# Modulation vectors of a two-block transformer kernel: one PSUM bank per set of tiles, one fold per set, and seven tiles moved from the attention steps to the q, k, v projections

## The chip, the cores and the metric

The kernel runs on one core of one Trainium2 chip. Its time is the device time of one execution in microseconds (us). Three runs of the kernel before took 2194.78, 2196.0 and 2197.2 us, so the median is 2196.0 us. Everything is in float32.

The engines are TensorE (PE; its weight loads are listed as PEld), VectorE (DVE), ScalarE (ACT), GpSimd (POOL) and SyncE (SP), which issues the loads of weights.

## The reference, cut to what matters

Two blocks run one after the other on a sequence of 256 tokens with 1024 channels (the first block also has 256 context tokens). The first block has two layers. In each layer, six vectors of 1024 numbers shift, scale and gate the activations. They come from a matrix product with a single row, once for the latent condition and once for the context condition:

```
mod   = s_lat @ ada_w[layer] + ada_b[layer]      # ada_w: (2, 1024, 6144)
mod_c = s_ctx @ ada_w[layer] + ada_b[layer]
sh1, sc1, g1, sh2, sc2, g2 = split(mod, 6)
h = rms_norm(x) * norm1_g * (1 + sc1) + sh1
y = mixer(h)                      # layer 0: Fourier and gating; layer 1: q, k, v and attention
x = x + g1 * y
x = x + g2 * conv_ffn(rms_norm(x) * norm2_g * (1 + sc2) + sh2)
```

The second block has a token mixer with two kinds of attention and then 32 experts, whose weights (402 MB) are all read from memory.

## The kernel before

Activations lie transposed (channels on the partitions), so that a modulation number is a scalar of its partition. Weights are loaded by SP in tiles of 2 MB into three slots of `ring`. ACT casts each tile (line 1828, `hi`) and DVE subtracts (line 1141, `lo`), which gives two parts in a faster matmul format. TensorE takes three products of the parts per tile (lines 290 to 292, `mm3`). `rows` computes one output of 128 rows: 8 x 3 = 24 matmuls into one PSUM bank.

The modulation matrix is cut into 24 tiles of 512 columns (tiles 0 to 11 belong to layer 0, and 12 to 23 to layer 1). For tile m four steps are taken:

- SP loads 2 MB (`mod`, line 2271). From tile 4 on there is one slot (`SL_C`), so the load of tile m waits until TensorE has used tile m - 1.
- `mod_rows(m)` on TensorE (line 436): 8 matmuls of 32 x 512, seen as 16 in the trace, into a bank of its own. The stationary operand is 32 columns of `s2`, of which the first two hold the conditions and the rest are zero.
- `mod_copy(m)` on ACT (line 1835) or DVE (line 1147) copies the bank to `zb`.
- `mod_fold(m)` on TensorE (line 444): 4 matmuls, seen as 8, sum the four column groups and turn the row into columns, into a second bank. `mod_add(m)` on DVE (lines 1154 and 1161) adds the bias and, for scales, multiplies by the gain of the norm.

Each engine works through a list written out by hand, in order. `take` gives banks in rotation (8 banks, those in `held` skipped), and TensorE waits there until the last reader of the bank is done. The order of TensorE around the change is this:

- Layer 0, mixer: rows of f, tile 4, rows of u with fold 4, tile 5 and fold 5 among them, and so on up to tile 9 and its fold in the first rows of the output projection. Tile 10 stands ahead of `sum_tokens(1)`, and fold 10 between it and `spread_tokens(1, 0)`.
- `ffn(0)`: 11 pairs of output blocks; tiles 11 to 15 follow pairs 1, 3, 5, 7 and 9, and the fold comes one `rows` later.
- Tile 16 stands ahead of `sum_tokens(2)` and fold 16 behind it. `spread_tokens(q, n)` begins with n filler matmuls (`warm`, line 451).
- q, k, v: 16 groups of `rows` ("qk", g), for g < 8 with 256 columns and then with 512. Behind each comes `headsum` (line 655). ACT takes a root, and DVE a reciprocal (line 1374) and a product (line 1378), which frees the bank. Then come 8 groups ("vv", i, n) in which 24 matmuls give v.
- The first attention: 19 steps for 32 units (one head, 128 queries), two units a step. At step s TensorE multiplies queries and keys of step s (line 699), transposes the probabilities of step s - 2 (line 706) and multiplies with v those of step s - 3 (line 725). DVE adds the bias made by POOL and takes the row extreme (line 1403), then scales the units of step s - 1 (lines 1409 and 1411). ACT takes the exponential (line 2007) and copies the transposed tiles (line 2017). In steps 2, 4, 6 and 8 ACT and DVE also do a quarter of a weight tile (`hi` and `lo` of `W_O`). Tiles 17 to 23 follow the odd steps 1 to 13, with the fold at the end of the next step.

SP issues its loads in one list too. Tile 17 is issued ahead of the last six weight tiles (`W_QKV + 3` to `+ 8`), and tiles 18 to 23 behind them.

Of the kernel before, what the change touches and what calls it, by code (L numbers as in the profile page):

```python
# [16 lines left out]
P = 128  # L17
# [30 lines left out]
def build(nc, a, out):  # L48
# [50 lines left out]
    s2 = sb("s2", [P, KC, 32])  # L99
# [14 lines left out]
    s2flat = s2[:, :, :].rearrange("p k v -> p (k v)")  # L114
    g8b8, alphaI = s2flat[:, 0:16], s2flat[:, 128:256]
# [19 lines left out]
    s_mw = [sem(f"s_modw{i}") for i in range(4)]  # L135
    s_x = [sem("s_x0"), sem("s_x1")]
# [104 lines left out]
    MPREV = {3: 2, 1: 0, 4: 3, 5: 1}  # L241
# [186 lines left out]
    def pe(e):  # L428
        def mod_rows(m):
            pt = take(e, ("mod", m))  # L430
            i, n = mland[m]
            e.wait_ge(s_mw[i], n)
            wt = view(ring, SLOT * MPLACE[m], KC, 512)
            for h in range(2):
                for g in range(4):
                    ins = e.matmul(pt[32 * g:32 * g + 32, :], s2[:, 2 * g + h, :], wt[:, 2 * g + h, :],  # L436
                                   start=h == 0, stop=h == 1, skip_group_check=True)
            ins.then_inc(fullsem(("mod", m)))
# [95 lines left out]
        for c in range(4):  # L534
            rows(("u", c), 512, 1, c)
            if c == 0:
                mod_fold(4)
            if c == 1:
                mod_rows(5)
            if c == 2:  # L540
                mod_fold(5)
# [4 lines left out]
        for n in range(4):  # L546
# [4 lines left out]
            if n == 0:  # L551
                mod_fold(6)
# [3 lines left out]
        mod_fold(7)  # L556
# [9 lines left out]
        for g in range(4):  # L566
# [16 lines left out]
            if g == 2:  # L583
                mod_fold(8)
        mod_rows(9)
        for i in range(2):
            e.wait_ge(s_wlo, cum[4 + i])
            for c in range(4):
# [3 lines left out]
                if i == c == 0:  # L592
                    mod_fold(9)
# [3 lines left out]
        mod_fold(10)  # L597
        spread_tokens(1, 0)


        def ffn(l, T, q, mods_at):
            ready_h = lambda k: e.wait_ge(s_hlo, hz0[q] + (T // L) * (k + 1))
            due = None
            for i in range(FC // 2):
# [5 lines left out]
                else:  # L610
                    for name, (c, v) in zip(names, ((0, 0), (0, 1), (1, 0), (1, 1))):
                        rows(name, T, t, c, v)
                        if due is not None:
                            mod_fold(due)
                            due = None
                wlast[t] = filled(names[3])
                if i in mods_at:
                    due = mods_at[i]
                    mod_rows(due)
# [27 lines left out]
        mod_fold(16)  # L647
        spread_tokens(2, 0)
# [12 lines left out]
        for g in range(4, 16):  # L661
# [10 lines left out]
            headsum(g - 1)  # L672
            wlast[t] = filled(("qk", g))
        for i in range(2):
# [3 lines left out]
            for n in range(4):  # L678
# [4 lines left out]
                if i == n == 0:  # L683
                    headsum(15)
            wlast[t] = filled(("vv", i, 3))
# [3 lines left out]
        due = None  # L689
        for step in range(19):  # L690
# [38 lines left out]
            if due is not None:  # L729
                mod_fold(due)  # L730
                due = None
            if step % 2 and step < 14:
                due = 17 + step // 2
                mod_rows(due)
# [392 lines left out]
    def dve(e):  # L1127
# [15 lines left out]
        def mod_copy(m):  # L1143
            if m >= 3:
                e.wait_ge(*filled(("fold", MPREV.get(m, m - 2))))
            e.wait_ge(*filled(("mod", m)))
            e.tensor_copy(zb[MCOPY.get(m, m % 2)], bank(("mod", m))[:, :]).then_inc(freesem(("mod", m)), 1)
# [95 lines left out]
        mod_add(4)  # L1243
        lo(2)
        mod_copy(5)
        mod_add(5)
# [3 lines left out]
        for n in range(4):  # L1250
# [4 lines left out]
            if n == 0:  # L1255
                mod_add(6)
            if n == 2:
                mod_copy(7)
        mod_add(7)
# [13 lines left out]
        for g in range(4):  # L1273
# [14 lines left out]
            if g == 2:  # L1288
                mod_add(8)
# [3 lines left out]
        mod_copy(9)  # L1293
        mod_add(9)
# [8 lines left out]
        def add_mod(m):  # L1303
            def at(k):
                if k == 1:
                    mod_add(m)
            return at

        e.wait_ge(*emptied(("eo", KC - 1)))
        norm(1, add_mod(10))  # L1310


        def ffn(l, T, mods_at):
            ns = T // L
            due = None
            for i in range(FC // 2):
                lo(W_UP[l] + i + 1)
                for j in (2 * i, 2 * i + 1):
# [9 lines left out]
                    if due is not None:  # L1328
                        mod_add(due)
                        due = None  # L1330
# [8 lines left out]
                if i in mods_at:  # L1339
                    due = mods_at[i]  # L1340
                    if due % 2:
                        mod_copy(due)
# [18 lines left out]
        ffn(0, 512, {1: 11, 3: 12, 5: 13, 7: 14, 9: 15})  # L1361
        e.wait_ge(*emptied(("d", 0, KC - 1)))
        norm(2, add_mod(16))
# [16 lines left out]
        for g in range(4):  # L1380
            r = slice(NE * g, NE * g + NE)
# [1115 lines left out]
```

## Time and profile before

| | us |
|---|---|
| span of the profiled execution, first to last instruction | 2197.4 |
| median of three timed runs | 2196.0 |
| TensorE busy, share of the span | 2081.5, 95% |
| VectorE busy | 845.3, 38% |
| ScalarE busy | 585.1, 27% |
| GpSimd busy | 71.5, 3% |

The page gives no device time for the profiled execution beside its span. The span stands 1.4 us above the median of the runs, so what lies around it is within the spread of the runs (2.4 us).

"Busy" is the time in which an engine has an instruction in work. In a list of groups, each row is a line of the kernel with engine, operation, tiles, shapes and count, then the busy time and the mean of one, then the idle time just before its instructions and what ended it. In a timeline each row is a start, a duration and the instructions merged under it; in brackets stands idle time and what ended it.

### The profile page before, as it was taken

What the parts mean: (1) busy time and instruction counts of PE and PEld (TensorE: products, weight loads), DVE (VectorE), ACT (ScalarE), POOL (GpSimd) and SP (SyncE); (2) the same over time, 40 slices, a digit from 0 to 9 for tenths busy, and PEclk for the clock granted to TensorE, in tenths of its full rate; (3) what the DMA queues carried; (4) which work ended last, traced back from release to release, by engine and by line L of the source; (5) the groups of instructions that cost most, each with busy time, mean ns of one, the idle gap of its engine ahead of it and who ended that gap; (6) DMA issues with size and microseconds to landing.
All of it is one profiled execution on the core that took longest, in us unless ns stands there. A gap on an engine that the chain in (4) does not pass through costs nothing.

```text
span 2197.4 us, 27385 instructions
## 1 busy us (share of the span) xinstructions
PE 2081.5 (95%) x11614; PEld 1392.2 (63%) x11614; DVE 845.3 (38%) x1566; ACT 585.1 (27%) x1002; POOL 71.5 (3%) x119
## 2 busy tenths in 40 slices
PE   7999999999999899999998999999999989998997
PEld 4787887878787579999988843433333333433332
DVE  4355533453583757755466521211211111111112
ACT  4223322342332646534365210000000000000001
POOL 0000000000000320000041000000000000000000
PEclk9999999999999999999999999999999999999999
DMA  9543433422421664545534899999999999999997
GB/s 368 200 151 115 153 115 122 160 80 95 176 77 51 227 219 152 175 161 187 181 108 152 330 371 398 427 427 429 428 427 428 428 428 428 427 427 428 428 409 299
DMA packets 164819, 592.88 MB, mean 270 GB/s; under 512 B 9138, under 2 KB 83890, under 8 KB 139348
## 3 DMA queue, kind: packets, MB, share of 16 engines
q1 hardware_dynamic: 163028, 589.68, 68.1%
q8 instruction: 94, 1.54, 0.3%
q10 hardware_dynamic: 1664, 1.39, 0.3%
q14 instruction: 33, 0.27, 0.0%
HBM read 590.00 MB, written 1.05 MB: 269 GB/s over the span
## 4 chain that ended last, share of the span: by engine, by line
PE 78%; DMA 14%; DVE 3%; ACT 2%; issue 1%; SPq 1%; ACTq 0%; DVEq 0%
PE ps L1007 23%; PE ps L290 14%; PE ps L291 14%; PE ps L292 14%; DMA ring<-in_w_up_dram 11%; DMA ring<-in_ada_w_dram 3%; PE ps L956 3%; PE ps L975 2%; PE ps L436 2%; DVE wr L1141 2%; ACT big L2128 1%; PE ps L1032 1%; PE ps L444 1%; PE ps L655 1%; PE ps L451 0%
## 5 line engine op out<-in xcount | busy, mean ns | idle before, releaser
L1007 PE MATMUL ps<-ring,big 128*64 128x512 f32 x3008 | 683.4, 606 | 57.7 <-DMA ring<-in_w_up_dram 37.0
L1007 PEld LDWEIGHTS ps<-ring,big 128*64 128x64 f32 x3008 | 245.1, 139 | 466.0 <-issue 458.8
L290 PE MATMUL ps<-h_hi,wr 128*128 128x512 f32 (+1 forms) x960 | 336.9, 351 | 2.2 <-DVE big L1378 0.9
L1141 DVE TENSOR_TENSOR wr<-ring,wr 128x1024 fp32r<-128x1024 f32 (+1 forms) x248 | 286.8, 1212 | 134.6 <-ACT wr L1828 134.5
L291 PE MATMUL ps<-h_lo,wr 128*128 128x512 f32 (+1 forms) x960 | 330.4, 344 | 0.0
L292 PE MATMUL ps<-h_hi,wr 128*128 128x512 f32 (+1 forms) x960 | 330.2, 344 | 0.0
L1828 ACT CAST wr<-ring 128x1024 fp32r<-128x1024 f32 (+1 forms) x248 | 239.2, 1032 | 115.8 <-PE ps L292 93.2
L290 PEld LDWEIGHTS ps<-h_hi,wr 128*128 128x128 f32 x960 | 182.3, 190 | 36.5 <-issue 9.6
L291 PEld LDWEIGHTS ps<-h_lo,wr 128*128 128x128 f32 x960 | 182.4, 190 | 22.0 <-issue 1.4
L292 PEld LDWEIGHTS ps<-h_hi,wr 128*128 128x128 f32 x960 | 182.2, 190 | 21.5
L2128 ACT ACTIVATE big<-ps,s 128x128 f32<-128x128 f32 x64 | 24.0, 456 | 357.5 <-PE ps L956 357.5
L1652 DVE TENSOR_SCALAR hT<-ps 128x512 f32<-128x512 f32 x32 | 20.6, 686 | 243.9 <-PE ps L1032 243.9
L1665 DVE TENSOR_SCALAR hT<-ps 128x512 f32<-128x512 f32 x32 | 22.0, 688 | 222.3 <-PE ps L1032 222.3
L290 PE MATMUL ps<-x_hi,wr 128*128 128x256 f32 x352 | 103.2, 293 | 3.5 <-DVE wr L1141 2.2
L291 PE MATMUL ps<-x_lo,wr 128*128 128x256 f32 x352 | 100.3, 285 | 0.0
L292 PE MATMUL ps<-x_hi,wr 128*128 128x256 f32 x352 | 100.3, 285 | 0.0
L1679 DVE COPY xT<-ps 128x512 f32<-128x512 f32 x16 | 11.1, 692 | 217.8 <-PE ps L1007 217.8
L2141 ACT ACTIVATE hT<-hT 128x512 f32<-128x512 f32 x32 | 19.6, 630 | 256.3 <-DVE hT L1652 256.3
L290 PEld LDWEIGHTS ps<-x_hi,wr 128*128 128x128 f32 x352 | 68.1, 194 | 8.7 <-issue 4.7
L291 PE MATMUL ps<-f_lo,wr 128*128 128x512 f32 x176 | 68.8, 391 | 0.0
L291 PEld LDWEIGHTS ps<-x_lo,wr 128*128 128x128 f32 x352 | 68.2, 194 | 0.0
L292 PEld LDWEIGHTS ps<-x_hi,wr 128*128 128x128 f32 x352 | 68.1, 193 | 0.0
(343 smaller groups left out, 2628.1 us busy)
## 6 DMA issues: line engine op xcount, KB each, us to landing
ring<-in_w_gate_dram SPq DMA_DIRECT2D x62, 2048.0 KB, 22.2
ring<-in_w_up_dram SPq DMA_DIRECT2D x59, 2048.0 KB, 18.3
ring<-in_w_down_dram SPq DMA_DIRECT2D x57, 2048.0 KB, 22.1
ring<-in_ada_w_dram SPq DMA_DIRECT2D x24, 2048.0 KB, 11.3
ring<-in_ffn_w_up_dram SPq DMA_DIRECT2D x44, 1024.0 KB, 7.6
ring<-in_ffn_w_down_dram SPq DMA_DIRECT2D x16, 1408.0 KB, 6.2
ring<-in_w_in_dram SPq DMA_DIRECT2D x9, 2048.0 KB, 7.9
ring<-in_odd_w_qkv_dram SPq DMA_DIRECT2D x6, 2048.0 KB, 7.9
```

The lines of the kernel that those rows point to most:

```text
L290: e.matmul(o, l[0], r[0], start=first, stop=False)
L291: e.matmul(o, l[0], r[1], start=False, stop=False)
L292: return e.matmul(o, l[1], r[0], start=False, stop=last)
L436: ins = e.matmul(pt[32 * g:32 * g + 32, :], s2[:, 2 * g + h, :], wt[:, 2 * g + h, :], start=h == 0, stop=h == 1, skip_group_check=True)
L444: ins = e.matmul(pt[:, 2 * c:2 * c + 2], zb[MCOPY.get(m, m % 2)][:, P * c:P * c + P], konst[:, 528:530], start=True, stop=True)
L956: ins = e.matmul(pt[:, P * c:P * c + P], yN[:, n, P * (4 * hf + c):P * (4 * hf + c) + P], Sx[turn_of(b)][:, 0, n, :], start=n == 0, stop=n ...
L975: ins = e.matmul(ps[2 * q + n][:, :], SgT[turn_of(b)][:, P * q:P * q + P], ySB[turn_of(b)][:, n, :], start=b == 0, stop=False, skip_group_ ...
L1007: ins = e.matmul(pts[hf][HALF[z], :], lhs[:, k, HALF[z]], wt, start=k == 0, stop=False, skip_group_check=True)
L1141: e.tensor_tensor(wr[:, x], ring[:, x], h.bitcast(F32), SUB).then_inc(s_wlo, 1)
L1665: e.tensor_scalar(u, bank(("u", b, hf))[:, :], 7.0, -7.0, MIN, MAX).then_inc(freesem(("u", b, hf)), 1)
L1828: e.copy(wr[:, o], ring[:, SLOT * (t % 3) + 1024 * p:SLOT * (t % 3) + min(1024 * p + 1024, width[t])]).then_inc(s_whi, 1)
L2128: ins = e.activation(XT[turn_of(b)][:, 4 + c, :], bank(("xt", b, 1))[:, P * c:P * c + P], ACT.Identity, bias=g8b8[:, 12 + c:13 + c], scale ...
```

## The change

Tiles 4 to 23 are put in three sets, 4 to 9, 10 to 15 and 16 to 23. All tiles of a set accumulate in one PSUM bank, which is held from the first tile to the last. `s2` gets a layout in which the two condition columns stand at 14 and 15 of each 32, so that a window shifted by 2j columns puts tile j of a set in rows 2j and 2j + 1, and adds zeros to the other rows. Each set has one copy (`set_copy`, on DVE), one fold (`set_fold`, 4 matmuls with 2n columns on the moving side, n tiles, and an output in pairs of columns) and one addition (`set_add`). The copies of ACT go for tiles 4 and up. Ahead of `spread_tokens(1)` and `(2)` there is no fold, and two filler matmuls take its place. Tiles 17 to 21 move behind q, k groups 6, 8, 10, 12 and 14, tiles 22 and 23 behind v groups (0, 0) and (0, 2), with the fold of the set behind v group (1, 2). SP issues the loads 18 to 23 among the q, k, v tiles. The fold uses `sel` in place of a constant, so its eight small DVE instructions move from behind the q, k, v stretch to the first mixer.

```diff
+    MSETS = ((4, 10), (10, 16), (16, 24))
+    MSET = {m: i for i, (m0, m1) in enumerate(MSETS) for m in range(m0, m1)}
+    MQK = {6: 17, 8: 18, 10: 19, 12: 20, 14: 21}
+    MVV = {(0, 0): 22, (0, 2): 23}
...
         def mod_rows(m):
-            pt = take(e, ("mod", m))
+            m0, m1 = MSETS[MSET[m]] if m in MSET else (m, m + 1)
+            j = m - m0
+            name = ("mods", MSET[m]) if m in MSET else ("mod", m)
+            if j == 0:
+                take(e, name, hold=m in MSET, by=(s_mrows, m1 - 4) if m in MSET else None)
+            pt = bank(name)
...
-                    ins = e.matmul(pt[32 * g:32 * g + 32, :], s2[:, 2 * g + h, :], wt[:, 2 * g + h, :],
-                                   start=h == 0, stop=h == 1, skip_group_check=True)
+                    at = 32 * (2 * g + h) + 14 - 2 * j
+                    ins = e.matmul(pt[32 * g:32 * g + 32, :], s2[:, at:at + 32], wt[:, 2 * g + h, :],
+                                   start=h == j == 0, stop=h == 1 and m == m1 - 1, skip_group_check=True)
...
+        def set_fold(i):
+            n = MSETS[i][1] - MSETS[i][0]
+            pt = take(e, ("folds", i))
+            e.wait_ge(*emptied(("mods", i)))
...
+            to = pt[:, 0:8 * n].rearrange("p (j c v) -> p c j v", c=4, v=2)
+            for c in range(4):
+                ins = e.matmul(to[:, c], zb[0][:, P * c:P * c + P], sel[:, 0:2 * n], start=True, stop=True)
...
         mod_rows(16)
         sum_tokens(2)
-        mod_fold(16)
-        spread_tokens(2, 0)
+        spread_tokens(2, 2)
...
             rows(("qk", g), L if g < 8 else 512, t, g % 4)
             headsum(g - 1)
+            if g in MQK:
+                mod_rows(MQK[g])
...
+                if (i, n) in MVV:
+                    mod_rows(MVV[i, n])
+                if (i, n) == (1, 2):
+                    set_fold(2)
...
-            if due is not None:
-                mod_fold(due)
-                due = None
-            if step % 2 and step < 14:
-                due = 17 + step // 2
-                mod_rows(due)
...
         mod(17)
-        for i in range(6):
-            w(W_QKV + i + 3)
-        for m in range(18, 24):
-            mod(m)
+        w(W_QKV + 3)
+        mod(18)
+        w(W_QKV + 4)
+        mod(19)
+        mod(20)
+        w(W_QKV + 5)
+        mod(21)
+        mod(22)
+        w(W_QKV + 6)
+        mod(23)
+        w(W_QKV + 7)
+        w(W_QKV + 8)
```

## Rows read from the trace of the kernel before

**Rows 1.** Page, busy time, share of the span and instructions of each engine.

```profile
PE 2081.5 (95%) x11614; PEld 1392.2 (63%) x11614; DVE 845.3 (38%) x1566; ACT 585.1 (27%) x1002; POOL 71.5 (3%) x119
```

**Rows 2.** Windows: engine busy, granted clock, DMA share, GB/s; projections, attention, experts.

```profile
602.00:712.00 110.00, 109.05 (x508) 88.64 (x509) 67.45 (x56) 33.66 (x50) 0.01 (x1) 1.00 0.19 67
712.00:793.00 81.00, 71.89 (x619) 43.05 (x618) 53.14 (x148) 51.34 (x117) 22.96 (x37) 0.98 0.72 246
...
1377.00:2135.00 758.00, 701.69 (x3216) 298.68 (x3214) 132.01 (x320) 55.42 (x122) 3.52 (x12) 0.98 1.00 426
```

**Rows 3.** Chain that ended last, start and duration in us, attention stretch.

```profile
715.69 9.46 DMA ring<-in_ada_w_dram
...
728.59 7.64 DMA ring<-in_ada_w_dram
```

**Rows 4.** Groups by line and form, attention stretch, 711 to 797 us.

```profile
L436 PE MATMUL ps<-ring,s 128*32 128x512 f32 x112 | 14.8, 648 | 7.7 <-DMA ring<-in_ada_w_dram 7.7
...
L444 PE MATMUL ps<-konst,zz 128*128 128x2 f32 x56 | 7.3, 252 | 0.0
```

**Rows 5.** Timeline of DVE, attention steps 3, 8, 9 and 15.

```profile
723.28 0.69 DVE L1403 CUSTOM_DVE_ANT_0 at<-ps,hT 128x512 f32<-128x512 f32 x1
...
750.34 0.69 DVE L1403 CUSTOM_DVE_ANT_0 at<-ps,hT 128x512 f32<-128x512 f32 x1 [2.19 <-PE ps L699]
...
751.76 0.98 DVE L1411 TENSOR_SCALAR at<-at,sm 128x512 f32<-128x512 f32 x1
...
752.85 0.49 DVE L1411 TENSOR_SCALAR at<-at,sm 128x512 f32<-128x512 f32 x1
...
754.52 1.23 DVE L1141 TENSOR_TENSOR wr<-ring,wr 128x1024 fp32r<-128x1024 f32 x1 [0.91 <-ACT wr L1828]
755.67 0.68 DVE L1403 CUSTOM_DVE_ANT_0 at<-ps,hT 128x512 f32<-128x512 f32 x1
...
758.57 0.42 DVE L1415 TENSOR_TENSOR o_lo<-ps,o_hi 128x256 fp32r<-128x256 f32 x1
...
784.95 0.69 DVE L1403 CUSTOM_DVE_ANT_0 at<-ps,hT 128x512 f32<-128x512 f32 x1 [1.02 <-PE ps L699]
```

**Rows 6.** Timeline of PE, attention step 10.

```profile
758.96 1.13 PE L699 MATMUL ps<-big 64*128 64x512 f32 x4
760.02 1.09 PE L706 MATMUL ps<-konst,at 128*128 128x128 f32 x8
761.04 1.09 PE L725 MATMUL ps<-ring,big 128*64 128x128 f32 x16
762.06 1.05 PE L444 MATMUL ps<-konst,zz 128*128 128x2 f32 x8
```

**Rows 7.** Timeline of ACT, end of each of the four rows of v, layer 0.

```profile
94.49 0.60 ACT L1897 ACTIVATE big<-ps 128x512 f32<-128x512 f32 x1 [1.25 <-PE ps L292]
100.84 0.60 ACT L1897 ACTIVATE big<-ps 128x512 f32<-128x512 f32 x1 [5.76 <-PE ps L292]
106.28 0.60 ACT L1897 ACTIVATE big<-ps 128x512 f32<-128x512 f32 x1 [4.84 <-PE ps L292]
113.85 0.60 ACT L1897 ACTIVATE big<-ps 128x512 f32<-128x512 f32 x1 [6.97 <-PE ps L292]
```

**Rows 8.** Timeline of PE, fold 10 between `sum_tokens` and `spread_tokens`.

```profile
192.65 1.32 PE L444 MATMUL ps<-konst,zz 128*128 128x2 f32 x8
```

**Rows 9.** Timelines of DVE and of PE, q groups.

```profile
606.55 0.48 DVE L1378 SCALAR_TENSOR_TENSOR big<-ps,sm,wk 128x256 f32<-128x256 f32 x1
...
609.97 0.39 PE L290 MATMUL ps<-h_hi,wr 128*128 128x256 f32 x1 [0.95 <-DVE big L1378]
```

**Rows 10.** DMA issues by line: count, KB each, median us from issue to landing.

```profile
ring<-in_w_gate_dram SPq DMA_DIRECT2D x62, 2048.0 KB, 22.2
...
ring<-in_ada_w_dram SPq DMA_DIRECT2D x24, 2048.0 KB, 11.3
```

**Rows 11.** Timeline of SP, first load of expert weights; its waits, 1140 to 1300 us.

```profile
1191.98 0.58 SPq L2350 DMA_DIRECT2D ring<-in_w_gate_dram  x1
...
SPq L2350 <- PE ps L292: 33.8, 3, 15.2
```

More of the change, by code:

```diff
@@ L596, in pe @@
         sum_tokens(1)
-        mod_fold(10)
-        spread_tokens(1, 0)
+        spread_tokens(1, 2)
         def ffn(l, T, q, mods_at):
@@ L1141, in lo, with set_copy, set_add @@
                 e.tensor_tensor(wr[:, x], ring[:, x], h.bitcast(F32), SUB).then_inc(s_wlo, 1)
[L1143 to L1147, printed above, removed]
+        def set_copy(i):
+            e.wait_ge(*filled(("mods", i)))
+            e.tensor_copy(zb[0], bank(("mods", i))[:, :]).then_inc(freesem(("mods", i)), 1)
+        def set_add(i):
+            m0, m1 = MSETS[i]
+            for l in range(2):
+                a0, a1 = max(m0, 12 * l), min(m1, 12 * l + 12)
+                if a0 < a1:
+                    m3 = mods[l][:, :].rearrange("p (c v) -> p c v", v=2)
+                    n, c0 = 4 * (a1 - a0), 4 * (a0 - 12 * l)
+                    ab = col("adab", 48 * l + c0, n).unsqueeze(2).to_broadcast([P, n, 2])
+                    e.wait_ge(*filled(("folds", i)))
+                    ins = e.tensor_tensor(m3[:, c0:c0 + n, :], bank(("folds", i))[:, 8 * (a0 - m0):8 * (a1 - m0)].rearrange(
+                        "p (c v) -> p c v", v=2), ab, ADD)
+            ins.then_inc(freesem(("folds", i)), 1)
+            l, n = (0, 1) if i == 0 else (1, i - 1)
+            c0 = 8 + 24 * n
+            m3 = mods[l][:, :].rearrange("p (c v) -> p c v", v=2)
+            g = col(("n1", "n2")[n], 8 * l, 8).unsqueeze(2).to_broadcast([P, 8, 2])
+            o = amuls[l][:, 16 * n:16 * n + 16].rearrange("p (c v) -> p c v", v=2)
+            e.wait_ge(*emptied(("folds", i)))
+            amul_at[l, n, 0] = amul_at[l, n, 1] = mark(e.scalar_tensor_tensor(o, m3[:, c0:c0 + 8, :], 1.0, g, ADD, MULT))
         def mod_add(m):
@@ L1242, in dve @@
             e.tensor_copy(fT[:, c, :], bank(("f", c))[:, :]).then_inc(freesem(("f", c)), 1)
-        mod_add(4)
+        for g in range(4):
+            r = slice(NE * g, NE * g + NE)
+            e.tensor_copy(sel[r, :], ident[r, NE * g:NE * g + NE]).then_inc(s_sel4, 1)
+            e.tensor_scalar(mod32[r, :], konst[r, 530:531], float(-NE * g), None, ADD).then_inc(s_sel4, 1)
         lo(2)
-        mod_copy(5)
-        mod_add(5)
         lo(3)
@@ L1379, in dve @@
         lo(W_QKV + 5)
-        for g in range(4):
-            r = slice(NE * g, NE * g + NE)
-            e.tensor_copy(sel[r, :], ident[r, NE * g:NE * g + NE]).then_inc(s_sel4, 1)
-            e.tensor_scalar(mod32[r, :], konst[r, 530:531], float(-NE * g), None, ADD).then_inc(s_sel4, 1)
+        set_copy(2)
+        set_add(2)
         def divide(u, w, n):
@@ L1885, in act @@
             hi(1, k, k + 1)
-        mod_copy(4)
         hi(2)
@@ L2017, in act @@
                     e.copy(turned_[u % 8], bank(("T", u))[:, :]).then_inc(freesem(("T", u)), 1)
-            if step % 2 and step < 14:
-                mod_copy(17 + step // 2)
             if step in (2, 4, 6, 8):
                 hi(W_O, step // 2 - 1, step // 2)
-        for m in (22, 23):
-            e.wait_ge(*filled(("fold", m)))
+        e.wait_ge(*filled(("folds", 2)))
         for i in range(4):
```

106 lines of the change are left out of this document (38 added, 68 removed).

## The prediction

> **What bounds the kernel now.** I read the page first, then the windows by stage, the chain in order of time, and the timelines of the engines where the change acts. TensorE is busy for 95% of the span [rows 1], so its list is what the end hangs on, until the experts. In the q, k, v window it is busy for 109.05 of 110.00 us, in the attention window for 71.89 of 81.00 us [rows 2]. In the attention stretch the chain runs through the loads of the modulation matrix: the load of tile 18 stands in it for 9.46 us, the next for 7.64, and four more follow in this manner [rows 3]. TensorE itself lies idle for 7.7 us of it on these loads [rows 4]. From 1377 us on the DMA share is 1.00 at 426 GB/s [rows 2], so the experts are bound by their loads. The first such load is issued at 1191.98 us, and the waits of SP for these loads around that point are for TensorE's rows [rows 11]. What is saved ahead of that point therefore brings the whole expert stage forward by as much.
>
> **Folds within TensorE's rows.** Each run of `rows` of v takes as long as from one ACT row to the next: 5.44 us when nothing stands between (100.84 to 106.28), 6.35 with fold 6 (94.49 to 100.84), 7.57 with the modulation rows of tile 7 (106.28 to 113.85) [rows 7]. So a fold costs 0.91 us of TensorE there, and the rows of a tile 2.13. Of 20 folds that go, 11 stand in such a stream (tiles 4 to 9 and 11 to 15). Two set folds take the places of folds 9 and 15. With the same four stationary loads I price a set fold as a fold, 0.91. Net 9 x 0.91 = 8.2 us less. The moving side grows from 2 to 12 or 16 columns in pairs; bounds for it: nothing more (the weight load sets the pace), or once more the whole fold, 0.91 for each of three, 2.7 in all. I take nothing, as the 2-column fold and the 128-column transposes [rows 6] both last about 1 us for 8 instructions.
>
> The Trainium skill speaks against this part: by PSUM — Partial Sum Buffer, section Specifications (TRN2), an output pattern that is not contiguous slows matmuls significantly. By the row the sum loses nothing, and by that rule taken as a doubling (my estimate) it would be 2.7 us smaller. No row of the kernel before has such an output from a fold.
>
> The copies and additions that go from ACT and DVE lie beside TensorE's rows and are worth nothing there: each engine is busy for a third to two thirds of a window [rows 2]. The same holds for the eight small instructions for `sel`, which move to a place where DVE waits for TensorE.
>
> **Folds 10 and 16.** Fold 10 takes 1.32 us and ends just as the scaled diagonal for `spread_tokens` is ready [rows 8]. Two filler matmuls take the place. I take 0; ends: -0.6 (the filler is shorter and the diagonal was waiting) and +0.5 (the filler ends later than the diagonal).
>
> **q, k, v: what is added.** Seven tiles of modulation rows come into a stretch in which TensorE is full. Behind a `headsum`, which is a plain matmul like them, I count the bare busy time, 14.8 / 7 = 2.1 us less the overlap of neighbours, 1.87 (six tiles); the one at v group (0, 2) costs the 2.13 of [rows 7]. That is 11.2 + 2.1 = 13.3 us; ends 13.0 and 14.9 (all at 2.13). The set fold adds 0.9.
>
> A held bank leaves seven in rotation. Now group 6 of q waits 0.95 us until DVE frees the bank of group 3 [rows 9]. With seven, group 4 waits for the bank of group 0 and group 5 for that of group 2, which DVE frees at 606.55 + 0.48 - 0.02 = 607.0. TensorE then does 24 matmuls of 0.12 us, 2.9, and a `headsum`, 0.6, and starts group 6 at about 610.4 in place of 609.97, with no wait there. That costs 0.45 us. In the k and v groups and in the feed-forward network a bank comes round after seven groups of 5.4 us, and DVE frees it within one or two. Ends: 0 and 1.4 (both waits in full).
>
> Loads: a load can be issued once the rows of the tile before are done. Tile 18 is then wanted after q group 7 and k group 8, 2.9 + 5.4 plus two `headsum`, 9.3 us later, tiles 19 to 22 after 11 to 13 us and tile 23 after 10.9. In the attention they took 7.6 to 9.5 us [rows 3], so none is late; at the median of 11.3 [rows 10] tile 18 would be 2.0 late and tile 23 0.4. I take 0, and 2.4 as the upper end. The weight tiles behind them in SP's list are wanted a tile later than they are issued, so they have time.
>
> Sum for this stretch: 13.3 + 0.9 + 0.4 = 14.6 us longer.
>
> **Attention: what is removed and what is late next.** From the 64 multiplications, transposes and products nothing goes. What goes is TensorE's seven modulation rows (14.8 us), seven folds (7.3) and the idle 7.7 [rows 4]. That is more than is gained, as DVE and ACT are late next. A step costs DVE 2.91 us: from 750.34 two row extremes, then two scales, the last from 752.85 to about 753.25. With the part of the output (0.42 at 758.57, every odd step from 5) it is 3.32. In the steps with a weight quarter (2, 4, 6, 8) DVE waits for the cast of ACT and goes on at +5.33 (750.34 to 755.67) [rows 5]. TensorE needs 1.06 + 1.02 + 1.02 = 3.10 for a step without modulation [rows 6].
>
> Step 3 starts at 723.28 and is fed by nothing that changes; step 15 starts at 784.95 [rows 5], so the twelve steps take 61.67 us now. Bound by DVE: steps 3, 10, 12 and 14 at 2.91 are 11.6, steps 4, 6 and 8 at 5.33 are 16.0, steps 5, 7, 9, 11 and 13 at 3.32 are 16.6, sum 44.2. In steps 10 to 14 TensorE needs 15.5 where DVE needs 15.4, so I add 0.3. Saved: 61.7 - 44.5 = 17.2 us. What follows step 15 is unchanged.
>
> **Sum.** -8.2 + 0 + 14.6 - 17.2 = -10.8 us. The profiled execution spans 2197.4 us, which becomes 2186.6; the median of the runs, 2196.0, becomes 2185.2.
>
> **Rivals.**
>
> 1. *Both scales of a step are held up by POOL.* Of the two scales in a step one takes 0.98 us and one 0.49 [rows 5]. The slow one runs while POOL makes the bias of a later unit. If in denser steps both fall on POOL's work, each of 12 steps costs 0.49 more, 5.9 us: 2191.1. Against it: POOL starts off the row extreme of the same step, whatever TensorE does, so its place in the step stays. The Trainium skill has the mechanism (SBUF — State Buffer, section SBUF: two separate sides: VectorE in a mode with two ports and GpSimd lock each other out for an instruction); the 0.98 against 0.49 agrees with it.
> 2. *TensorE alone bounds the attention.* If DVE and ACT can run ahead, the twelve steps cost 12 x 3.10 = 37.2, saved 24.5, in all -18.1: 2177.9. Against it: in step 8 DVE's wait of 0.91 for ACT's cast has nothing to do with TensorE [rows 5].
> 3. *The experts do not follow.* If the stream of expert loads had a start of its own, nothing would be seen of what is saved: 2196. For it: DMA share 1.00 from 1377 on [rows 2]. Against it: the waits of [rows 11].
> 4. *Slower: the modulation loads arrive late in q, k, v.* The place is the wait of TensorE ahead of tiles 18 to 23. If a load took as long as the expert ones do in a full queue, 22.2 us [rows 10], the six would be late by 12.9, four times 9.6 and 11.3 us, 62.6 in all: 2196 - 10.8 + 62.6 = 2248. It decides against the change once the six are late by 1.8 us on average, that is at some 14 us a load. For it: weight tiles are now between them in the one queue. Against it: the DMA share in that window is 0.19 [rows 2], and the seven tiles add 14.7 MB to 110 us.
>
> **How the numbers follow.** Forecast 0.77, rival 1 0.08, rival 2 0.06, rival 3 0.05, rival 4 0.04. The forecast's own ends are 2182 and 2190 (rows of a tile +1.6, loads +2.4, filler and banks +-1, folds +2.7, not all at once). The range for 8 in 10 reaches part of the way to rivals 1 and 2: 2179 to 2191. A measurement tells this kernel from no change at about 0.2%, 4.4 us, so at 2191.6. Faster: the forecast, rivals 1 and 2, 0.91. Same: rival 3 and a little of the rest, 0.05. Slower: rival 4, 0.04.
>
> **What would show it.** In the profile of the changed kernel: the first attention some 64 us from its first to its last matmul, in place of 81; DVE steps of 5.33 and of 2.9 to 3.3 us with no wait for TensorE in the first half; 7 x 16 modulation matmuls between 615 and 700 us with no DMA wait; the q, k, v stretch 14 to 15 us longer; the four runs of v rows 5.44 us apart but for tile 7; a set fold of about 1 us. The first expert load about 10.8 us earlier, and the steady stage as long as before. The prediction is wrong if TensorE waits for `in_ada_w_dram` between q, k groups, if the attention keeps its length, or if the first expert load comes earlier and the end does not.

## The result, and the profile after

| | before | changed |
|---|---|---|
| median of timed runs, us | 2196.9 (17 runs) | 2191.7 (17 runs) |
| ratio, 95% interval | | 0.9975, 0.9969 to 0.9981 |
| mean of all timed runs of the study, us | 2196.7 (91 runs) | 2191.3 (28 runs) |
| span of the profiled execution, us | 2197.4 | 2186.6 |
| the profiled execution's own time, us | about 2199.0 (span + 1.6) | 2188.25 |

The kernel is 5.4 us faster by the means (standard error 0.4), 0.25% by the ratio. Where both are given, an execution of the kernel before takes 1.55 to 1.72 us longer than its span (one of the changed kernel 1.62 to 2.21). So the profiled execution before took about 2199.0, and what lies around the span is not nothing, as I had taken it from the three runs shown. The forecast was 10.8. The span of the profiled execution is the forecast one to a tenth, 2186.6, and that is a coincidence, as the stages show. All means below are over all timed runs of a kernel, with their standard error. The kernels were timed in several groups of runs, each beside runs of the kernel before; the means of the kernel before in these groups lie between 2196.1 and 2197.1, so a difference between kernels of two groups can carry up to 1 us of that.

Busy time on the page of the changed kernel (the row that answers to [rows 1]):

```profile
PE 2064.8 (94%) x11486; PEld 1375.3 (63%) x11486; DVE 842.1 (39%) x1544; ACT 577.6 (26%) x988; POOL 72.1 (3%) x119
```

TensorE is busy for 16.7 us less. Windows by stage of the changed kernel (busy us of PE, PEld, DVE, ACT, POOL, then granted clock, DMA share, GB/s), for projections, attention and experts as in [rows 2]:

```profile
593.30:719.90 126.60, 125.78 (x627) 93.52 (x626) 68.11 (x51) 33.76 (x49) 0.00 (x0) 0.98 0.45 159
719.90:785.00 65.10, 54.87 (x466) 35.23 (x466) 51.92 (x140) 47.73 (x111) 22.94 (x37) 0.97 0.35 111
1373.00:2131.00 758.00, 698.34 (x3216) 298.60 (x3214) 131.72 (x320) 55.44 (x122) 3.52 (x12) 0.98 1.00 426
```

The DMA work has moved from the attention (share 0.72 to 0.35) into q, k, v (0.19 to 0.45). The expert stage is as it was.

**Folds in streams.** Ends of the four rows of v on ACT (timeline, start and duration in us):

```profile
92.91 0.60 ACT L1906 ACTIVATE big<-ps 128x512 f32<-128x512 f32 x1 [3.18 <-PE ps L296]
98.34 0.60 ACT L1906 ACTIVATE big<-ps 128x512 f32<-128x512 f32 x1 [4.84 <-PE ps L296]
103.78 0.60 ACT L1906 ACTIVATE big<-ps 128x512 f32<-128x512 f32 x1 [4.84 <-PE ps L296]
111.34 0.60 ACT L1906 ACTIVATE big<-ps 128x512 f32<-128x512 f32 x1 [6.96 <-PE ps L296]
```

The distance of 6.35 us with fold 6 in it [rows 7] is 5.43 now. The first `headsum` of the changed kernel, and below it that of the kernel before:

```profile
590.65 1.19 PE L670 MATMUL ps<-part,konst 128*128 128x256 f32 x4 [2.71 <-DVE wr L1155]
```

```profile
599.01 2.97 PE L655 MATMUL ps<-part,konst 128*128 128x256 f32 x6 [2.72 <-DVE wr L1141]
```

That is 8.4 us earlier, for 8.2 forecast.

**q, k, v.** TensorE timeline of the changed kernel, q and k groups (L670 is `headsum`, L447 the rows of a tile, L294 the first matmul of q group 4):

```profile
592.28 1.19 PE L670 MATMUL ps<-part,konst 128*128 128x256 f32 x2 [0.44 <-ACT part L1977]
594.22 0.58 PE L294 MATMUL ps<-h_hi,wr 128*128 128x256 f32 x1 [0.75 <-DVE big L1396]
...
625.20 1.02 PE L670 MATMUL ps<-part,konst 128*128 128x512 f32 x2
631.55 1.02 PE L670 MATMUL ps<-part,konst 128*128 128x512 f32 x2
632.50 1.92 PE L447 MATMUL ps<-ring,s 128*32 128x512 f32 x16
639.96 1.02 PE L670 MATMUL ps<-part,konst 128*128 128x512 f32 x2
...
713.55 0.96 PE L462 MATMUL ps<-sel,zz 128*128 128x16 f32 x8
```

A k group takes 6.35 us from `headsum` to `headsum`, with the rows of a tile 8.41: 2.06 for a tile, where I had 1.87. No row of L447 waits for a load. In the first lines TensorE waits for ACT and for the bank that DVE has yet to free. The set fold takes 0.96 us, for 0.91 forecast. From the first to the last `headsum` it is 85.6 us (kernel before 74.1), from there to the first S 43.8 (38.65), together 16.6 us more, for 14.6 forecast.

**Attention.** From the first product of queries and keys (called S below) to the last part of the output, in the changed kernel:

```profile
720.02 2.85 PE L719 MATMUL ps<-big 64*128 64x512 f32 x12
...
783.10 0.37 ACT L2014 CAST o_hi<-ps 128x256 fp32r<-128x256 f32 x1 [1.28 <-PE ps L745]
```

And in the kernel before:

```profile
711.79 1.99 PE L699 MATMUL ps<-big 64*128 64x512 f32 x8
...
792.69 0.37 ACT L2011 CAST o_hi<-ps 128x256 fp32r<-128x256 f32 x1 [1.27 <-PE ps L725]
```

It is 63.1 us, before 80.9. Groups by line and form from 719 to 786 us (last column: what TensorE waited for ahead of them):

```profile
L726 PE MATMUL ps<-konst,at 128*128 128x128 f32 x128 | 18.9, 282 | 8.5 <-DVE at L1426 8.5
L745 PE MATMUL ps<-ring,big 128*64 128x128 f32 x256 | 18.2, 288 | 0.3 <-ACT ring L2020 0.3
L719 PE MATMUL ps<-big 64*128 64x512 f32 x64 | 18.1, 652 | 1.3 <-issue 1.3
```

Both lines of [rows 4] are gone, and TensorE waits 8.5 us for DVE, where it waited 7.7 for the loads. The row extremes that open steps 4 to 8 on DVE:

```profile
731.49 0.68 DVE L1418 CUSTOM_DVE_ANT_0 at<-ps,hT 128x512 f32<-128x512 f32 x1
...
734.38 0.68 DVE L1418 CUSTOM_DVE_ANT_0 at<-ps,hT 128x512 f32<-128x512 f32 x1
...
739.70 0.68 DVE L1418 CUSTOM_DVE_ANT_0 at<-ps,hT 128x512 f32<-128x512 f32 x1
...
742.93 0.68 DVE L1418 CUSTOM_DVE_ANT_0 at<-ps,hT 128x512 f32<-128x512 f32 x1
...
748.25 0.68 DVE L1418 CUSTOM_DVE_ANT_0 at<-ps,hT 128x512 f32<-128x512 f32 x1
```

They stand 2.89, 5.32, 3.23 and 5.32 us apart, the pitches of the forecast (2.91, 5.33, 3.32) with no wait for TensorE.

**Behind the attention**, where nothing was changed, it is 1403.5 us to the end of the span, in the kernel before 1404.7. This makes the span look right: -8.4 + 16.6 - 17.8 - 1.2 = -10.8. The 1.2 is not of the change: in three traces of each kernel (below) that rest is 1404.7, 1401.9 and 1403.8 us before, 1403.5, 1405.6 and 1405.4 after.

### The profile page after: what moved, and what is told of

The parts are those of the page before. It is cut to its first block, busy times and chain, and to the rows that moved or that the text cites. A ratio compares the mean times of both kernels' runs of the same rounds, so it can differ in the third digit from the quotient of the medians.

```text
span 2186.6 us, 27036 instructions
## 1 busy us (share of the span) xinstructions
PE 2064.8 (94%) x11486; PEld 1375.3 (63%) x11486; DVE 842.1 (39%) x1544; ACT 577.6 (26%) x988; POOL 72.1 (3%) x119
## 4 chain that ended last, share of the span: by engine, by line
PE 77%; DMA 13%; DVE 4%; ACT 3%; issue 2%; SPq 0%; ACTq 0%; POOL 0%; DVEq 0%; POOLq 0%
PE ps L1021 22%; PE ps L294 14%; PE ps L295 14%; PE ps L296 14%; DMA ring<-in_w_up_dram 11%; PE ps L970 3%; PE ps L989 2%; DVE wr L1155 2%; PE ps L447 2%; ACT big L2128 1%; DMA ring<-in_even_w_in_dram 1%; DMA ring<-in_w_down_dram 1%; ACT wr L1838 1%; PE ps L1046 1%; PE ps L476 1%
## 5 line engine op out<-in xcount | busy, mean ns | idle before, releaser
L294 PE MATMUL ps<-h_hi,wr 128*128 128x512 f32 (+1 forms) x960 | 336.3, 350 | 2.8 <-DVE zz L1160 0.9
L294 PEld LDWEIGHTS ps<-h_hi,wr 128*128 128x128 f32 x960 | 183.0, 191 | 41.0 <-issue 14.5
L294 PE MATMUL ps<-x_hi,wr 128*128 128x256 f32 x352 | 103.0, 293 | 3.5 <-DVE wr L1155 2.2
L294 PEld LDWEIGHTS ps<-x_hi,wr 128*128 128x128 f32 x352 | 68.1, 193 | 8.4 <-issue 4.4
## 6 DMA issues: line engine op xcount, KB each, us to landing
ring<-in_w_up_dram SPq DMA_DIRECT2D x59, 2048.0 KB, 18.3
```

Of the source, the lines that this page charges most:

```text
L294: e.matmul(o, l[0], r[0], start=first, stop=False)
```

## The experiments

**The same two kernels once more.** No edit.

> The changed kernel unaltered, for a second trace and more runs. In the first comparison its profiled execution spans 2186.6 us, 10.8 less than the profiled one of before (2197.4), as the sum of the prediction says, but its runs have a median of 2191.7 against 2196.9, 5.2 less. Theory A (the two profiled executions stood at the fast and the slow end of their kernels): the second trace spans 2188 to 2192 us, the stage up to the first expert load ends some 8 to 11 us earlier than before in both, and the rest of the difference lies in the granted clock of TensorE, which the executions share out by chance. Theory B (something in the changed kernel itself is late in most executions, and was not in the profiled one): the second trace shows one stage, q, k, v or the attention, longer by 3 us or more than in the first.

Measured: 2191.86 us (11 runs), ratio 0.9976 (0.9967 to 0.9985), span 2188.7, inside theory A's 2188 to 2192; q, k, v and the attention are as long as in the first trace, so theory B falls.

> The kernel before unaltered, for a second trace. Theory A: it spans 2193 to 2197 us, less than the first trace of before (2197.4), with the same stages to within 2 us in sum and fewer stretches at the lower clock. Theory B: it spans 2197 us like the first.

Measured: 2196.94 us (11 runs), ratio 0.9999 (0.9990 to 1.0009), span 2197.8. That is theory B's span and not theory A's 2193 to 2197: both traces of the kernel before lie above the mean of its runs. The first profiled execution of the kernel before stands 2.3 us above the mean of its runs, that of the changed one 3.0 below. Windows of the two traces of the changed kernel show one reason; first trace:

```profile
810.00:813.40 3.40, 3.40 (x9) 2.22 (x9) 0.78 (x4) 0.18 (x1) 0.00 (x0) 0.51 1.10 354
813.40:816.80 3.40, 3.40 (x20) 2.57 (x19) 3.21 (x9) 1.93 (x4) 0.00 (x0) 0.99 0.12 36
```

Second trace, the same stretch:

```profile
810.10:816.90 6.80, 6.80 (x18) 4.68 (x19) 2.44 (x8) 1.18 (x4) 0.00 (x0) 0.50 0.57 184
```

Right behind the norm after the attention, a pause of TensorE, the granted clock is 0.5 (the lower level, 1.2 GHz) for 3.4 us in the one and for 6.8 us in the other; at 1158 us it is the same. TensorE is busy throughout in both (3.40 of 3.40 us, 6.80 of 6.80). One kernel thus spans 2186.6 or 2188.7.

**The folds alone.** Sets 0 and 1 as changed, tiles 16 to 23 one by one as before:

```diff
-MSETS = ((4, 10), (10, 16), (16, 24))
+MSETS = ((4, 10), (10, 16))
 # and the rows, folds, copies, loads of 16 to 23 where the kernel before has them
```

> Sets 0 and 1 (tiles 4 to 15) as in the changed kernel; tiles 16 to 23 as in the kernel before, each with its own bank, copy, fold and addition, 17 to 23 in the attention steps, and their loads behind the q, k, v tiles. By the prediction's terms this has the 8.2 us of the folds in the streams and none of the move (14.6 longer, 17.2 shorter, 2.6 in all): 8.2 us faster than before, 2.6 slower than the changed kernel. If the move is what costs time in most executions, it is as fast as the changed kernel (5 us under before) or faster. If the folds are worth less than 0.91 us each, it is 3 to 5 us under before and slower than the changed kernel.

Measured: 2189.41 us (6 runs), ratio 0.9966 (0.9954 to 0.9978). This is the expectation's second case, as fast as the changed kernel or faster. The same kernel once more:

> The kernel with sets 0 and 1 as changed and tiles 16 to 23 one by one as before, once more, since the verdict on the moved tiles rests on its six timed runs: they had a mean of 2189.3 at a mean granted clock of 0.9867, the changed kernel 2191.3 at 0.9845 (28 runs). If the changed kernel does run at a lower clock (theory C in a new form: its TensorE pauses more often for DVE and in the q groups, and the clock falls more often for it), this one is again at 0.986 or more, and at 2188.5 to 2190. If that was chance (theory A, scatter alone), clock 0.9845 and 2190 to 2193.

Measured: 2190.47 us (6 runs), mean 2189.7, ratio 0.9967 (0.9954 to 0.9980), granted clock 0.986; the twelve runs have a mean of 2189.5 +- 0.7 at a granted clock of 0.9863 +- 0.0005, the changed kernel 2191.3 +- 0.4 at 0.9845 +- 0.0003. The folds bring 7.2 +- 0.7 us, and what the forecast took for a gain of 2.6, the move of the seven tiles, costs 1.8 +- 0.8. That is little over two standard errors, and the intervals of the two ratios overlap. In the traces the end of the attention stands 1.7 us earlier with the tiles moved (783.1 against 784.8), so some 3.5 us of the timed runs are not to be found in the traces up to that end. Behind it the two traces of this kernel take 1402.5 and 1403.1 us, the three of the changed kernel 1403.5, 1405.6 and 1405.4: 2.0 more on average, with the clock low for 3.4 or 6.8 us at 810 and at 1158 where this kernel has at most 3.4. But the kernel before scatters there by 2.8 us, so the traces suggest a place for part of the 3.5 and do not show it.

**What the tiles cost where they are.** The changed kernel without the rows and loads of tiles 17 to 23:

```diff
-            if g in MQK:
-                mod_rows(MQK[g])
...
-                if (i, n) in MVV:
-                    mod_rows(MVV[i, n])
 # and mod(17) to mod(23) in SP's list
```

> The changed kernel with the modulation rows and the loads of tiles 17 to 23 left out (so the last seven tiles of the modulation are missing from the output; tile 16, the set fold and everything behind it stay). The timed runs of the changed kernel have a mean of 2191.3, those of the kernel with tiles 16 to 23 as before 2189.3, where the traces put the changed one 1.7 ahead at the end of the attention. Theory B (the attention of the kernel before is shorter in its timed runs than in its traces, the rows in q, k, v cost what the trace says): six tiles at 2.06 and one at 2.13 go, 14.5, so 2176.8; the kernel with the tiles in the attention is then 12.5 above it, where the traces say 16.2. Theory C (the seven tiles cost more in the q, k, v groups of a timed run than in the trace, 18 us by the difference): 2173.

Measured: 2177.51 us (5 runs), mean 2176.9 +- 1.3, 14.4 +- 1.3 below the changed kernel, ratio 0.9910, at theory B's number. TensorE's groups in its attention have the same wait for DVE (8.7 us), and its granted clock is the lowest of all, 0.9836. Its trace has something that no trace of the changed kernel has. Windows of its attention and of three stretches in it:

```profile
706.80:771.30 64.50, 55.42 (x450) 35.35 (x449) 51.57 (x139) 47.27 (x109) 22.95 (x37) 0.92 0.32 104
712.60:716.01 3.41, 3.41 (x12) 1.45 (x10) 3.26 (x9) 2.33 (x6) 2.31 (x4) 0.50 0.36 135
729.67:733.08 3.41, 3.41 (x22) 2.66 (x24) 2.94 (x9) 2.94 (x8) 1.32 (x2) 0.50 0.00 0
746.74:750.15 3.41, 3.41 (x22) 2.68 (x24) 2.96 (x9) 2.78 (x7) 1.33 (x2) 0.50 0.00 0
```

The instructions of this attention are those of the changed kernel, but the clock is low three times, each time behind a pause of TensorE of 1.8 to 2.7 us (once in the traces of the changed kernel), and it takes 64.5 us, 1.4 more. In the traces q, k, v and the attention are together 12.5 us shorter, where timed runs have 14.4.

**What the loads cost where they were.** The kernel of the folds alone, without the loads of tiles 18 to 23:

```diff
-        for m in range(18, 24):
-            mod(m)
```

> Tiles 16 to 23 one by one as before, but the loads of tiles 18 to 23 left out: their rows read the weights of tile 17 (the modulation of tiles 18 to 23 is therefore wrong), every matmul, fold and copy stays. In the trace of that kernel TensorE waits 8.6 us in the attention for these loads. If timed runs wait as long (theory C, or plain scatter of the traces): 2189.3 - 8 = about 2181. If in timed runs the loads land sooner and TensorE hardly waits (theory B): less than 5 us gained, 2184.5 to 2188. In its trace the attention from its first S to its last output part should be 81.4 - 8.5 = 73 us.

Measured: 2179.48 us (5 runs), mean 2179.6 +- 0.4, so 9.9 +- 0.8 us less. Theory B, which wanted less than 5, falls. Groups of TensorE in the attention, with the loads:

```profile
L447 PE MATMUL ps<-ring,s 128*32 128x512 f32 x112 | 14.7, 647 | 8.6 <-DMA ring<-in_ada_w_dram 8.6
L469 PE MATMUL ps<-konst,zz 128*128 128x2 f32 x56 | 7.3, 252 | 0.0
```

Without them:

```profile
L447 PE MATMUL ps<-ring,s 128*32 128x512 f32 x112 | 13.5, 598 | 0.0
L469 PE MATMUL ps<-konst,zz 128*128 128x2 f32 x56 | 7.3, 252 | 0.0
```

The attention goes from 81.4 to 71.5 us: the 8.6 of waits and 1.2 of the rows themselves, 647 to 598 ns each (the clock was 0.98 in the one, 1.00 in the other). The timed runs agree. So the tiles in q, k, v and the loads in the attention cost in timed runs what the traces say to within 2 us, and yet the two kernels stand 3.5 us from where their traces put them. The third piece, the rows and folds that leave the attention, was not taken out alone, and with errors of 1.3, 0.4 and 0.7 these runs don't tell where the 3.5 arise.

**Another moment.** Both kernels with two memsets of POOL ahead of the first loads (about 1 us):

```diff
+        e.memset(xT[:, 0:1, :], 0.0).then_inc(s_begin, 1)
+        e.memset(xT[:, 1:2, :], 0.0).then_inc(s_begin, 1)
...
+        e.wait_ge(s_begin, 2)
```

> The kernel before with its first loads held back by two memsets of POOL, about 1 us. All its work is the same, at another moment of the clock. Theory A (the two profiled executions of a kernel fall alike on the clock and aren't typical): low stretches at other places than 193, 599, 725 and 818 us, and a span that moves by more than the 1 us, down towards 2196.5 + 1 - 1.7. Theory B: the attention is 81 to 84 us as in the other traces. Rival: everything as before, shifted by 1 us.

Measured: span 2197.3, attention 79.3 us (80.9, 84.2, 81.4 and 81.2 in the four other traces with these loads in it; their waits for the loads run from 6.4 to 9.4 us). No theory has its number: the span did not fall towards 2195.8 (A), the attention is shorter than B's 81 to 84, and the span did not grow by 1 us (the rival).

> The changed kernel with its first loads held back in the same way. Theory A: other low stretches than at 28, 592, 735 and 810 us and a longer span, towards 2191.3 + 1 - 1.7 = 2190.6, with the attention still 63 us and q, k, v still 129.4. Theory C: q, k, v or the attention longer by 2 us or more. Rival: a span of 2187.6 to 2189.7, everything as in the first trace.

Measured: span 2189.4, attention 63.1, the stretch from the first `headsum` 85.5, low clock at 592 (6.8 us), 736, 811 (6.8) and 1159 (6.8). This is the rival, everything as in the first traces, with a span inside its 2187.6 to 2189.7. Theory A wanted 2190.6 and low stretches at other places, and nothing of theory C's growth is seen. The clock falls at the same steps of the kernel as without the delay; how long it stays low from 811 and from 1159 us differs from trace to trace. Three traces of the changed kernel span 2186.6, 2188.7 and 2189.4, and the mean span of its 28 timed runs is 2189.5. The first trace was the early one.

**Three or four tiles in TensorE's pauses.** The pauses of 8.5 us in the new attention are room for rows. Tiles 17 to 20 stay, 21 to 23 go into attention steps 2, 6 and 10, and the set fold to the attention's end:

```diff
-    MQK = {6: 17, 8: 18, 10: 19, 12: 20, 14: 21}
-    MVV = {(0, 0): 22, (0, 2): 23}
+    MQK = {6: 17, 8: 18, 10: 19, 12: 20}
+    MAT = {2: 21, 6: 22, 10: 23}
...
+            if step in MAT:            # between S and the transposes
+                mod_rows(MAT[step])
```

> Tiles 17 to 20 in q and k as in the changed kernel, the rows of 21, 22 and 23 in attention steps 2, 6 and 10 between S and the transposes, where TensorE waits 2.9, 0.2 (and 1.9 in step 8) and 2.0 us for DVE in the trace of the changed kernel; the set's bank is held to the end of the attention, its fold stands ahead of the rows of W_O. By those waits 3 x 2.06 = 6.2 us go from q, k, v and come back in the attention as 0.5 to 1: 2191.3 - 5.5 = 2186, and the v stretch (last headsum to first S) goes from 43.8 to 38.7. If the waits were not free time (the loads of 22 and 23 late, or the held bank stops S and T), the attention grows by 3 us or more: 2189 or above.

Measured: 2186.15 us (5 runs), mean 2185.9 +- 0.7, ratio 0.9949 (0.9937 to 0.9962): faster than both kernels, by 10.8 and by 5.4 us. TensorE's timeline around steps 2 and 10 of this kernel:

```profile
715.89 1.93 PE L447 MATMUL ps<-ring,s 128*32 128x512 f32 x16
718.70 0.63 PE L724 MATMUL ps<-konst,at 128*128 128x128 f32 x4 [0.89 <-DVE at L1424]
...
751.33 1.30 PE L715 MATMUL ps<-big 64*128 64x512 f32 x4 [1.94 <-DVE sm L1416]
752.56 3.39 PE L447 MATMUL ps<-ring,s 128*32 128x512 f32 x16
755.88 1.09 PE L724 MATMUL ps<-konst,at 128*128 128x128 f32 x8
```

At step 2 the rows fill the pause: 0.89 us is left of 2.71. At step 10 they miss it. The pause, 2.01 at the transposes in the changed kernel, now stands ahead of S (a held bank leaves fewer in rotation, and S waits for DVE's row extreme, L1416, to free one), and the rows behind it take 3.39 us at the lower clock. So the attention grows by 3.2 us where I expected 0.5 to 1, which is the size of the second case, though the time is that of the first. The traces have the two stages 4.1 us shorter together, the timed runs 5.4 +- 0.8. Against the kernel of the folds alone the gain is 3.6 +- 0.9 (3.8 +- 1.4 against its six runs of the same group).

With four tiles (20 to 23, at steps 2, 5, 8 and 10):

> As the kernel with three, but only tiles 17 to 19 in q and k, and the rows of 20 to 23 in attention steps 2, 5, 8 and 10. The four cost 8.2 us where they were; TensorE's waits for DVE up to step 10 are 9.9 in the trace of the changed kernel, but the last two loads follow each other within 8 to 10 us, which is what they took in the kernel before (7.6 to 9.5), so some 2 us come back: 2191.3 - 6.5 = 2185. If each load takes 11.3: 2188.

Measured: 2185.45 us (5 runs), mean 2185.6 +- 1.0, the attention 66.5 us. No better than three.

**Do the pauses cost more than their time?** Fillers where TensorE waits for DVE in the changed kernel:

```diff
                     pt = take(e, ("T", u))
+                    if u % 2 == 0 and step in (2, 4, 8, 10):
+                        warm(pt, 3 if step == 2 else 2)
                     e.wait_ge(s_div, u + 1)
```

> The changed kernel with filler matmuls (128x384 on constants, into a transpose bank before its transposes, nothing of them is used) in attention steps 2, 4, 8 and 10, where TensorE waits for DVE: 3, 2, 2 and 2 of them, 6.2 us in all out of 9.9 us of waits. They free nothing and are needed by nobody. If the changed kernel loses time because its pauses bring the clock down (it ran at 0.9845, the kernels with the modulation in the attention at 0.9863 and 0.9862), the clock rises to 0.986 and the time falls to about 2189.5. If the pauses cost nothing: 2191.3, or up to 1 us more where a filler ends later than DVE.

Measured: 2189.26 us (7 runs), mean 2189.3 +- 0.4, ratio 0.9969 (0.9958 to 0.9980), clock 0.9857 +- 0.0007. By the means, useless matmuls in the pauses made the kernel 2.0 +- 0.5 us faster. But the two kernels were timed in different groups: against the runs of the kernel before beside them the gain shrinks to 1.2 +- 0.7, and the intervals of the ratios overlap. A gain is likely and not shown. Groups of TensorE in the attention of its trace:

```profile
L728 PE MATMUL ps<-konst,at 128*128 128x128 f32 x128 | 19.0, 286 | 3.9 <-DVE at L1428 3.8
...
L476 PE MATMUL ps<-konst 128*128 128x384 f32 x18 | 6.9, 509 | 0.0
```

The wait is 3.9 in place of 8.5 us, and the attention is as long as before in this trace (63.1), as DVE sets its pace. Low clock in it stands at 744 us, where it stood at 735. Nothing ahead of the attention's end got shorter: at the first `headsum` the clock is low for 10.2 us in this trace, where the changed kernel has 6.8, and from the first to the last `headsum` it takes 86.8 us, 1.2 more.

**The held bank.** Tile 16 in its own bank with its own fold, so that none is held in the q groups:

```diff
-    MSETS = ((4, 10), (10, 16), (16, 24))
+    MSETS = ((4, 10), (10, 16), (17, 24))
...
+        mod_fold(16)
-        spread_tokens(2, 2)
+        spread_tokens(2, 0)
```

> The changed kernel with tile 16 in a bank of its own and one fold of its own ahead of spread_tokens(2), so that no bank is held in q groups 0 to 6; tiles 17 to 23 stay one set in q, k, v. The held bank is charged with TensorE's waits of 0.44 and 0.75 us around 592 to 594 us and with the longer low clock there (6.8 us in every trace of the changed kernel, 3.4 in those without a held bank), 1.1 us between the first and the last headsum by the traces (85.6 against 74.2 + 5 x 2.06). So this stretch should be 84.5, the low stretch at 591 us 3.4, the time 2191.3 - 1.1 = 2190.2. If the rows of a tile alone explain the stretch (2.28 each): 85.6 and 2191.3.

Measured: 2188.06 us (6 runs), mean 2188.2 +- 0.9, ratio 0.9965 (0.9953 to 0.9977). First to last `headsum` 84.6 us, as expected. Window of low clock at the first `headsum`, the changed kernel:

```profile
591.60:598.40 6.80, 5.61 (x22) 4.68 (x22) 6.40 (x6) 5.37 (x9) 0.00 (x0) 0.50 0.56 213
```

Tile 16 alone:

```profile
590.40:593.80 3.40, 3.29 (x8) 2.24 (x9) 1.60 (x1) 1.49 (x4) 0.00 (x0) 0.50 1.05 405
593.80:597.20 3.40, 3.40 (x28) 3.35 (x28) 3.33 (x5) 2.69 (x4) 0.00 (x0) 1.00 0.33 116
```

The shorter stretch is shown by the traces, and its price is 1.0 us. The timed runs gained 3.1 +- 0.9 (2.3 +- 1.1 against the runs beside them). It would be easy to read the windows as cause and effect: TensorE waits in the first, so the clock stays low. Another trace speaks against this. The kernel with both tile 16 alone and three tiles in the attention (the last one below) has no wait in that stretch once the first `headsum` has begun, and its clock is low for 6.8 us all the same:

```profile
591.96:598.79 6.83, 6.28 (x22) 5.23 (x23) 4.94 (x6) 3.78 (x8) 0.00 (x0) 0.50 0.79 294
```

```profile
592.43 3.34 PE L671 MATMUL ps<-part,konst 128*128 128x256 f32 x6 [2.39 <-DVE wr L1156]
```

Yet from its first to its last `headsum` it is 0.9 us shorter than its counterpart with the held bank, in which the clock is low for 6.8 us too. So 0.9 to 1.0 us is what holding the bank costs there, whichever length the low stretch has. How this is shared between the wait for the bank and the slow clock was not taken apart, and the edit also puts a fold where two filler matmuls stood.

**One cause or two?** Both edits:

> The changed kernel with both edits: tile 16 in its own bank and the filler matmuls in the attention. Alone they brought 2191.3 to 2188.2 and to 2189.3. Two causes that add: 2191.3 - 3.1 - 2.0 = 2186.2. One cause, which either edit removes: 2188 to 2189. By the traces (which show 1.1 for the bank and nothing for the fillers): 2190.2.

Measured: 2188.43 us (5 runs), mean 2188.2 +- 0.4, ratio 0.9964 (0.9950 to 0.9977). This is the case of one cause, and as well that of fillers worth nothing: it is the kernel with tile 16 alone once more. Its stretches are 84.6 and 63.1 us. Together they are worth 3.1 +- 0.5 in timed runs (2.3 +- 0.8 against the runs beside them), where the traces show the 1.0 of the bank. Tile 16 alone, and three tiles in the attention:

> The kernel with tiles 21 to 23 in attention steps 2, 6 and 10 (2185.9) and tile 16 in a bank of its own. If the held bank costs 1.1 as the traces say: 2184.8. If it costs the 3.1 of the timed runs: 2182.8.

Measured: 2185.14 us (5 runs), mean 2185.7 +- 0.5, ratio 0.9951 (0.9937 to 0.9964). Beside three tiles in the attention the repair of the bank gives nothing that can be told (its stretch is 0.9 shorter, 82.6 for 83.5 us). The 2182.8 that the 3.1 of the timed runs would give was not reached. The three mixed kernels stand at 2185.6 to 2185.9, and any of them beats the changed kernel by 5.4 to 5.7 us.

## Why the prediction was wrong

Of the 10.8 us forecast the timed runs have 5.4 +- 0.4.

- *Folds, -8.2.* Right: 8.4 in the trace, 7.2 +- 0.7 in timed runs. The set folds take 0.96 us with their output in pairs of columns, so the slowing that the Trainium skill names (PSUM — Partial Sum Buffer, section Specifications (TRN2)), which I had taken as a doubling, did not show in outputs of this size.
- *Folds 10 and 16, 0.* Nothing is seen of them: the stages are shortened by the net nine folds and 0.2.
- *q, k, v, +14.6: mis-sized by 2.0.* It measured 16.6. "I count the bare busy time, 14.8 / 7 = 2.1 us less the overlap of neighbours, 1.87" failed: it is 2.06 (five tiles, from `headsum` to `headsum`), and the two in v with the set fold came to 5.1. "That costs 0.45 us" for the held bank failed too: 1.0, by the kernel with tile 16 alone. I had followed the banks of groups 4 to 6 by the times of the kernel before. In the changed kernel TensorE waits at another place, 0.75 us ahead of group 4, in a stretch where the clock is low for 6.8 us in place of 3.4. Both terms lay inside the ends that I gave.
- *Loads in time, 0.* Right, with room.
- *Attention, -17.2.* Right in the mechanism and nearly in size: bound by DVE, by the pitches forecast, 17.8 in the trace (18.3 against the mean of five traces with the loads in it).
- *Rivals.* None came. Both scales of a step were not slow together (0.97 and 0.49 us on DVE, as before), TensorE alone did not set the pace, the first expert load came earlier (1180.8 for 1192.0) and the end with it, and no modulation load was late.
- *"The profiled execution spans 2197.4 us, which becomes 2186.6; the median of the runs, 2196.0, becomes 2185.2."* This step failed. The span did become 2186.6, by luck: the q, k, v error of +2.0 was made up by 0.8 more gained in folds and attention, and by 1.2 behind the attention, where nothing was changed. That execution is 3.0 us faster than the mean of its kernel, and the one it was worked out from 2.3 slower than its own. A forecast from one trace carries an error of the size of a kernel's scatter (timed runs of the changed one differ by 7 us), against a gain of 5.
- *The move of the seven tiles, +14.6 - 17.2 = -2.6.* In timed runs it came out as +1.8 +- 0.8. Of these 4.4 us the traces up to the end of the attention give 0.9 (-1.7 in place of -2.6).

What is left, some 3.5 us between the kernel of the folds alone and the changed one, is the part whose cause stays open. I take it that the new pauses let the clock fall more often. For it speaks the trace without the rows of tiles 17 to 23, in which the same attention has three low stretches behind pauses and takes 1.4 us more. So do the fillers, with a gain of 1.2 to 2.0 us that is likely and not shown, and some of the mean granted clocks: 0.9845 with pauses and held bank, 0.9853 to 0.9858 with either edit or both, 0.9863 with the tiles in the attention and the folds in sets. Against it speaks the kernel before, which has all seven tiles in the attention and none of these pauses: its mean granted clock is 0.9848 +- 0.0002 (74 runs), no more than that of the changed kernel, and the kernel with three tiles in the pauses and tile 16 alone has 0.9850 +- 0.0011. So it stays possible that the kernel of the folds alone was timed on its fast side, as well as that the pauses cost clock. Open as well are the place in the kernel and why the two edits do not add.

## What to carry to other kernels

When work is taken from an engine that is busy throughout, ask what it will wait for next and put work into those pauses: moving all seven tiles out of the attention lost 1.8 +- 0.8 us in timed runs against leaving them there, moving four of them and keeping three in the pauses gained 3.6 +- 0.9. Price a held buffer at every turn of its rotation, the first ones behind a pause included (here 1.0 us where 0.45 was counted). For effects under half a per cent, take the stage lengths from several traces and the total from timed runs, and widen the range by the scatter of single executions.

## What was not expected of the hardware

After a pause of TensorE the granted clock was 0.5 for 3.4 us in one execution of the changed kernel and for 6.8 us in the next, behind the same instructions and with TensorE busy throughout in both; by this and the like one kernel's traces span 2186.6, 2188.7 and 2189.4 us. The loads of 2 MB in the attention made TensorE wait for 6.4 to 9.4 us from one trace to the next, with the same attention code. Filler matmuls in the pauses of an engine did not slow the kernel, and by the means it was 2.0 +- 0.5 us faster, although no stretch up to the end of the attention got shorter in the trace.
